# Query latents of the third attention as seven half-size block products, in a two-layer hybrid encoder

### Which function is being tuned?

```python
for l in range(DEPTH):                       # DEPTH = 2, s = 256, d = 1024
    h = _rms_norm(x, mix_norm_g[l])
    aq, ak, av, bq, bk, bv, cq, ckv, ckr, gates = _split_cols(h @ w_in[l])
    #   512 columns each for a and b; cq 384, ckv 256, ckr 32, gates 3 * 1024
    oa = _diff_attention(aq, ak, av, ...)                  # 4 heads, two softmaxes each
    ob = _dilated_attention(bq, bk, bv, slopes_b)          # 8 heads
    oc = _mla_attention(cq, ckv, ckr, positions, ...)      # norms cq and ckv, projects them again
    br = jnp.einsum('bsnc,ncd->bsnd', jnp.stack([oa, ob, oc], axis=2), w_branch[l])
    x = x + jnp.sum(sigmoid(gates) * br, axis=2) @ w_out[l]
    x = x + _cross_attention(...)
    x = x + _hier_moe(...)                                 # 32 experts, all of them streamed from HBM
```

### Which lines change?

The columns of c0 and c1 become a sixth early double, CQ, in two weight turns and two turns for sums. Its seven half products go into steps 3 to 6 (two, two, two, one). Its four weight sums stand in VectorE's order ahead of the join of BQ, before the first attention; its join stands first in step 7. The job c2 waits for that join, and ScalarE's two squares of the latents move to step 7. Being two turns more, the list shifts all later turns by two slots.

```diff
-EARLY_DOUBLES = ("aq", "ak", "av", "bq", "bk", "bv")
-AQ, AK, AV, BQ, BK, BV = range(6)
+EARLY_DOUBLES = ("aq", "ak", "av", "bq", "bk", "cq", "bv")
+AQ, AK, AV, BQ, BK, CQ, BV = range(7)
...
-for _at in (OFF_AQ, OFF_AK, OFF_AV, OFF_BQ, OFF_BK):
+for _at in (OFF_AQ, OFF_AK, OFF_AV, OFF_BQ, OFF_BK, OFF_CQ):
     add_double(_at, _at + 256)
-T_C = len(TURNS)
-TURNS += [("in", OFF_CQ), ("in", OFF_CQ + 256), ("in_last", 3584)]
+T_C2 = len(TURNS)
+TURNS.append(("in_last", 3584))
 add_double(OFF_BV, OFF_BV + 256)
...
+          3: (CQ, ("p1", "p6")), 4: (CQ, ("p2", "p7")), 5: (CQ, ("q5", "p4")), 6: (CQ, ("q3",)),
...
-JOBS = [(n, T_C + i, 1, e) for i, (n, e) in enumerate([("c0", "dve"), ("c1", "dve"), ("c2", "dve")])]
+JOBS = [("c2", T_C2, 1, "dve")]
...
-FILL = {4: ["c0"], 6: ["c1"], 7: ["c2"], 8: ["kr", "cs"], 12: ["cq0"], 13: ["cqr", "cq1"], 14: ["ck0", "cr"],
+FILL = {7: ["c2"], 8: ["kr", "cs"], 12: ["cq0"], 13: ["cqr", "cq1"], 14: ["ck0", "cr"],
         15: ["ck1", "as0", "as1"], 16: ["cv0"], 17: ["cv1"]}
-HALF_FILL = {3: "c0", 5: "c1"}
...
-                    if i == 5:
-                        wait_copied(act, l, "c0")
+                    if i == 7:
+                        wait_double_joined(act, l, CQ)
                         nc.scalar.activation(c_squares[0], cT[:, 0:2, :], ACT.Square).then_inc(ca_squared, 1)
-                    if i == 7:
-                        wait_copied(act, l, "c1")
                         nc.scalar.activation(c_squares[1], cT[:, 2:4, :], ACT.Square).then_inc(ca_squared, 1)
...
                 join_double(l, 2)
                 sum_double(l, 4)
+                sum_double(l, CQ)
                 join_double(l, 3)
                 for i in range(X0 + LAG_OUT + 1):
                     if i == 3:
                         join_double(l, BK)
+                    if i == 7:
+                        join_double(l, CQ)
...
-                if first:
-                    if n < 2:
-                        wait_double_joined(pe, l, BK)
...
+                if n < 2:
+                    wait_double_joined(pe, l, CQ)
...
                 elif n == AV and b == 2 or n == BK:
                     wait_double_joined(pe, l, AQ)
+                elif n == CQ:
+                    wait_double_joined(pe, l, BK)
```

More of the change, by code:

```diff
@@ L164 @@
 NE = len(EARLY_DOUBLES)
-DOUBLE_BANKS = [(0, 2, 1), (5, 3, 5), (2, 4, 2), (6, 7, 6), (0, 1, 0), (1, 0, 1),
+DOUBLE_BANKS = [(0, 2, 1), (5, 3, 5), (2, 4, 2), (6, 7, 6), (0, 1, 0), (1, 0, 1), (1, 0, 1),
                 (0, 1, 0), (1, 0, 1), (5, 6, 5), (2, 3, 2), (4, 5, 4), (7, 2, 7)]
@@ L471, in double_out @@
             else:
-                to = {AQ: q0, AK: ka, BQ: q1, BK: kb}[n]
+                to = {AQ: q0, AK: ka, BQ: q1, BK: kb, CQ: cT}[n]
                 low, high = (to[:, 2 * i:2 * i + 2, :] for i in range(2))
@@ L1380, in job @@
                 kind, i = name[:-1], name[-1]
[L1381 to L1384, removed]
+                if name == "c2":
                     nc.vector.tensor_copy(cT[:, 4, :], b2[:, 0, :])
@@ L1947, in tokens, with job @@
                 return last
-            def job(l, name, first=True, rest=True):
+            def job(l, name):
                 n = JOB_NAMES.index(name)
                 turn, frees = JOBS[n][1:3]
-                if first:
-                    if n < 2:
-                        wait_double_joined(pe, l, BK)
[L1955 to L1958, removed]
+                if n < 2:
+                    wait_double_joined(pe, l, CQ)
+                elif name in ("cq0", "cqr"):
+                    wait_double_joined(pe, l, BV)
+                else:
+                    wait_copied(pe, l, JOB_NAMES[n - 2])
                 if turn is not None:
@@ L2439, in _ @@
                     for name in FILL.get(i, []):
-                        job(l, name, first=name not in HALF_FILL.values())
-                    if i in HALF_FILL:
-                        job(l, HALF_FILL[i], rest=False)
+                        job(l, name)
                     if i in PIECES:
```

### What does the profiler show before the change?

How to read it: one execution, slowest core, us unless ns; L and a number is a source line. 1 busy time by engine, 2 the same in 40 slices (tenths; PEclk the granted TensorE clock), 3 DMA queues, 4 the chain that set the end, 5 groups by cost and what they waited for, 6 DMA issues and landing times.

```text
span 1613.8 us, 20545 instructions
## 1 busy us (share of the span) xinstructions
PE 1312.6 (81%) x8538; PEld 798.1 (49%) x8538; DVE 576.1 (36%) x1175; ACT 279.3 (17%) x699; POOL 33.4 (2%) x46
## 2 busy tenths in 40 slices
PE   8999999999657566677699999999996656667666
PEld 7986699764212122233279758996632211312211
DVE  5776553253221121121165756432532121121121
ACT  2235421141000000000032453111400000000002
POOL 2000000010000000000000000000100000000000
PEclk9999999999877888788899999999998788878878
DMA  9743246769999999999985332676799999999996
GB/s 305 236 135 108 71 146 230 290 231 362 417 422 421 421 409 422 421 421 421 420 283 188 120 92 71 207 272 238 258 388 421 421 422 422 420 422 421 421 422 278
DMA packets 143923, 504.06 MB, mean 312 GB/s; under 512 B 9424, under 2 KB 83216, under 8 KB 96720
## 3 DMA queue, kind: packets, MB, share of 16 engines
q1 hardware_dynamic: 140224, 494.41, 78.8%
q0 software_dynamic: 1712, 4.04, 0.8%
q10 hardware_dynamic: 1888, 4.19, 0.7%
HBM read 501.56 MB, written 1.05 MB: 311 GB/s over the span
## 4 chain that ended last, share of the span: by engine, by line
PE 55%; DMA 39%; DVE 2%; SPq 2%; issue 1%; ACT 1%; DVEq 0%; ACTq 0%
DMA ring<-in_w_dram 39%; PE banks L2048 16%; PE banks L1940 8%; PE banks L2321 7%; PE banks L2389 5%; PE banks L2501 3%; PE banks L2041 3%; SPq L661 2%; PE banks L2228 2%; PE banks L2216 1%; PE banks L2249 1%; PE banks L2270 1%; PE banks L2536 1%; PE banks L2487 1%; PE banks L1946 1%
## 5 line engine op out<-in xcount | busy, mean ns | idle before, releaser
L2321 PE MATMUL banks<-ring,v 128*32 128x512 f32 x1888 | 296.4, 761 | 178.5 <-DMA ring<-in_w_dram 169.1
L2321 PEld LDWEIGHTS banks<-ring,v 128*32 128x32 f32 x1888 | 80.1, 135 | 381.2 <-issue 378.8
L2389 PE MATMUL banks<-ring,probT 128*32 128x512 f32 x960 | 146.7, 736 | 81.7 <-DMA ring<-in_w_dram 74.8
L2389 PEld LDWEIGHTS banks<-ring,probT 128*32 128x32 f32 x960 | 38.5, 131 | 173.1 <-issue 164.3
L2048 PE MATMUL banks<-hT,ring 128*128 128x128 f32 x960 | 117.3, 276 | 0.4 <-ACT hT L863 0.4
L2048 PEld LDWEIGHTS banks<-hT,ring 128*128 128x128 f32 x960 | 112.5, 192 | 3.3 <-issue 2.8
L1575 DVE COPY q<-banks 128x512 f32<-128x512 f32 x16 | 11.1, 692 | 241.3 <-PE banks L2389 210.0
L1571 DVE TENSOR_TENSOR q<-banks,q 128x512 f32<-128x512 f32 x16 | 11.1, 692 | 212.8 <-PE banks L2321 212.8
L2270 PE MATMUL banks<-v,h 128*128 128x128 f32 x512 | 65.4, 288 | 13.4 <-issue 13.1
L2270 PEld LDWEIGHTS banks<-v,h 128*128 128x128 f32 x512 | 62.0, 201 | 28.2 <-issue 28.2
L1564 DVE TENSOR_SCALAR q<-q 128x512 f32<-128x512 f32 x16 | 6.8, 427 | 158.2 <-ACT q L977 158.2
(11 more groups left out here) (382 smaller groups left out, 1776.8 us busy)
## 6 DMA issues: line engine op xcount, KB each, us to landing
ring<-in_w_dram SPq DMA_DIRECT2D x348, 1024.0 KB, 19.2
ring<-in_w_in_dram SPq DMA_DIRECT2D x52, 1024.0 KB, 7.4
ring<-in_w_branch_dram SPq DMA_DIRECT2D x8, 1024.0 KB, 5.2
ring<-in_w_out_dram SPq DMA_DIRECT2D x8, 1024.0 KB, 9.3
ring<-in_w_dram SPq DMA_DIRECT2D x16, 512.0 KB, 13.9
shared<-in_w_dram SPq DMA_DIRECT2D x6, 1024.0 KB, 5.8
ring<-in_w_branch_dram SPq DMA_DIRECT2D x8, 512.0 KB, 6.2
k<-in_w_dram SPq DMA_DIRECT2D x4, 1024.0 KB, 11.9
```

The source lines that it names most:

```text
L2321: last = nc.tensor.matmul(bank[2 + m][e * CAP:(e + 1) * CAP, :], xt[:, k, e * CAP:(e + 1) * CAP], ws[e](r), start=k == 0, stop=k == KD - 1)
L2389: last = nc.tensor.matmul(bank[6 + half][e * CAP:(e + 1) * CAP, :], hiddenT[:, k, e * CAP:(e + 1) * CAP], ws[e](2 * r + half), start=k == ...
```

### How fast was the old version?

| | before |
|---|---|
| time, median of 3 (lowest to highest) | 1615.12 us (1615.04 to 1615.21) |
| time of the profiled execution, its span | 1615.59 us, 1613.8 us |
| TensorE matmul busy | 1312.6 us (81%) |
| VectorE busy | 576.1 us (36%) |
| ScalarE busy | 279.3 us (17%) |
| read from HBM | 501.56 MB, 311 GB/s over the span |
| chain that ended last | TensorE 55%, DMA 39%, VectorE 2% |

### What was expected?

TensorE was taken to set the pace in the first attention; its saving was to be waited away, plus 0.3 + 0.35 = 0.65 us a layer, 1.3 us in two, giving 1616.4 us, range 1613.2 to 1618.8.

### Did it help?

About level: a run takes 0.36% more time than it did.

The changed kernel takes 1621.58 us (median of 6 runs, 1620.05 to 1622.28) against 1615.08 us (6 runs beside them, 1614.60 to 1616.33): a ratio of 1.0036, 95% interval 1.0026 to 1.0046. It is 6.5 us slower. The profiled execution took 1620.3 us with a span of 1618.5 us, so its trace shows 4.7 us of the 6.5.

The account below looks back on a forecast made before the run.

Parts of the forecast that it names:

- The saving on TensorE: First attention: seven half products (13.1 us) replace four projection halves (14.5 us), sparing 1.4 us a layer, 1.7 to next start.
- The wait for the join: Before c2: VectorE's join after its last step 6 sum starts c2 near 113.85 against 113.54, losing the saving plus 0.3 us.
- The charge for the sums ahead: Ahead of the first attention: four sums, 4.7 us in a row, delay the first maxima about 1 us; charged 0.35 us.
- the 0.6 us of slack: Behind the first maxima: ScalarE's exponentials and copy have some 0.6 us to spare before TensorE needs that copy.
- the two terms: First attention: 0.3 us for c2's wait on the join plus 0.35 us for the sums ahead, 0.65 us a layer.
- The slots come free early enough: Weight loads: the slots the new double takes were claimed free in time, with HBM bytes unchanged; no cost was charged.

### Why was the prediction wrong?

The prediction was 1616.4 us, no change that counts; the kernel took 1621.6 us, 6.5 us more than before. The main cause is VectorE's order of work. The four weight sums ahead of the first attention and the join behind another sum make TensorE wait 0.8 and 1.8 us in each layer. With both put elsewhere in VectorE's order, and all else as changed, the kernel took 1615.7 us, ratio 1.0001 to the kernel before. The mechanisms were named by the prediction; the step that failed is the size of what is given back. Beyond the saving, TensorE was to lose 0.65 us a layer, 0.35 to the sums ahead and 0.3 to the join. It lost 1.7 us, 1.1 to the sums and 0.6 to the join, and a fall of its clock behind the second wait was not in the sum.

- **The saving on TensorE was right.** 1.4 us a layer was forecast, 1.7 counted to the next start. The attention runs in steps, and the four that hold the seven products (steps 3 to 6) became 1.32 us shorter together. The last of them, with a single product, is 1.67 us shorter; the three with two products each are 0.35 us longer together.
- **The wait for the join was right in kind, and forecast at half its size.** The prediction had c2, the next projection job, wait until VectorE, after its last sum for BV (the values of attention B), joins the query latents; c2 was to start 0.3 us later than before. That is what happens: the sum ends, the join follows at once and takes 1.9 us, and c2 starts 0.1 us after it. With that sum behind the join the gap ahead of c2 fell from 1.76 to 0.63 us and the kernel took 1618.8 us. From step 6's scores to c2 it was 6.49 us, where 6.54 was forecast and 6.23 measured before. What the forecast left out is that these scores come 0.35 us later, after the three longer steps. So the term is 0.6 us and not 0.3.
- **The charge for the sums ahead was mis-sized.** It was 0.35 us a layer; up to the scores of step 3 the sums cost 1.09 us in the first layer (16.25 us instead of 15.16) and 1.15 in the second. The prediction's own terms make more than it charged: weights there at 73.5 us, 4.7 us of sums and 1.95 us of join give 80.15, which is 1.5 us behind 78.66, the first maxima of before, and less the 0.6 us of slack 0.9. It put the join's end at 79.8 and the delay at about 1 us. Measured, the join ended at 80.0 and the maxima came 1.27 us later. The rest comes from TensorE: it reached its first scores 0.43 us earlier in this execution, so against TensorE the copy that it needs was not 1.26 but 1.69 us later. The sums do not stand still when TensorE moves, since their weights are loaded into slots that TensorE frees: in the three profiled executions that have them there they start 4.0 to 4.2 us ahead of the first scores, where the forecast had 4.4. That their start on the clock of the trace was forecast so well (73.5, measured 73.4) was luck. With the sums in step 0, where VectorE had 4.8 us to spare, the stretch was 15.17 us and the kernel took 1620.0 us.
- **Together** the two terms were to be 0.65 us a layer; the attentions became 1.77 and 1.84 us longer, 3.6 us in two layers.
- **A cost of the gap itself was missing from the sum.** Behind the gap of 1.77 us ahead of c2 the granted clock of TensorE fell to half in some executions, and c2 took 5.38 instead of 3.69 us. That was seen behind two of the six such gaps in three profiled executions (two of the changed kernel, one with the sums in step 0), and behind none of the four gaps of 0.63 us. Worked out from these few, two layers at one in three and 1.7 us make 1.1 us, an estimate. It may be part of why moving both pieces wins 5.9 us, while the attentions of the two traces differ by 4.4.
- **"The slots come free early enough" was wrong for one load.** Two idle slots put into the kernel before, and nothing else, made it 1617.1 us, ratio 1.0015 (1.0006 to 1.0024). BV's first weights are then loaded later, and its first sum waited 1.72 us for them in the second layer; with that sum two steps later the ratio was 1.0004 (0.9995 to 1.0013). In the trace of the changed kernel this wait does not show, because VectorE comes to that sum later there; it cannot be added to the rest. With the sums in step 0 it is back, 0.5 us in each layer.
- **What stays open:** of the 6.5 us, 3.6 are in the attentions by the trace and about 1.1 in the clock by that estimate. The remaining microsecond or two are not placed. The experts' stretch varies by as much from one execution to the next, and whether the shifted slots cost something there was not settled: with both pieces moved the attentions are 0.8 us shorter than before in two layers, and yet the time is 0.6 us longer, within an interval of 1.5 us to either side.

That VectorE keeps the order in which its work is written is told by a page as well: the Trainium skill, "TensorE: Matmul & The Clock Gate", section "Architectural detail: the array is 16× 32×32, not 1× 128×128", states that ScalarE's and VectorE's queues are strictly first in, first out. By that rule the trace agrees: the join stood 1.14 us behind a sum that had nothing to do with it.

### What carries over to other kernels?

Work moved off the bottleneck engine onto an idle one is free only where that engine's own order has a hole: price it from the first thing behind it that the bottleneck waits for, and measure the hole against the bottleneck, not on the clock of the trace. When a plain job becomes one with a join, the next job on the same banks starts with that join, so put nothing that can wait ahead of it. A ring that grows by two turns reloads every later slot two turns later; look for the first consumer that was only just in time.

### What did the runs show of the hardware?

A gap of 1.77 us on TensorE, in work that had run at the full granted clock of 1.00 (2.4 GHz) for over 30 us, was followed by a granted clock of 0.50 (1.2 GHz) in two of six cases; the sixteen matmul records (128x256, float32) behind it then took 5.38 us instead of 3.69. The clock was back at 1.00 some 4 us after the gap. The same gap left the clock alone in the other four cases, and a gap of 0.63 us did so in all four. The Trainium skill, "TensorE: Matmul & The Clock Gate", section "What's actually happening", tells of just these two levels and that the engine's recent activity chooses between them. On the two levels the traces agree, with 0.50 and 1.00 behind the same gap; what decided between them here is not shown.
